# Moving the normalised stream and everything behind it in SBUF from byte 192 to byte 128 of a 512-byte line

## The chip, the cores and the metric

The kernel runs on one core of one Trainium2 chip. The metric is device time in microseconds (us), the median of several runs. Before the change it is 1628.47 us, the median of 3 runs (1627.74 to 1630.31). The profiled execution spans 1626.4 us from its first to its last instruction.

## What is computed

Two transformer-like blocks, one after the other, on 512 tokens of width 1024 in float32. The first has a gated delta rule, a sparse attention, a depthwise convolution, a cross attention to a memory of 256 tokens and an MLP. The second has two gated branches and a gated FFN. Cut to what matters:

```
h = rms_norm(x, norm_mix);  proj = h @ w_in                    # 1024 -> 2764 (+ padding)
x = x + concat(y_a, y_b, y_c) @ w_out
x = x + cross_attention(rms_norm(x, norm_cross), rms_norm(mem, norm_mem)) # wq, wkv, wo
x = x + square(relu(rms_norm(x, norm_mlp) @ mlp_w1)) @ mlp_w2  # 1024 -> 4096 -> 1024
h = rmsnorm(x, ln1_g);  proj = h @ w_in_2                      # 1024 -> 7168
x = x + (sigmoid(..) * (y_a @ w_out_a) + sigmoid(..) * (y_b @ w_out_b)) @ w_o
x = x + (silu(rmsnorm(x, ln2_g) @ w_ffn_gate) * (h @ w_ffn_up)) @ w_ffn_down  # 1024 -> 2816
return rmsnorm(x, final_g)
```

Nearly all of the arithmetic is the weight products `h @ w`.

## The kernel before

Activations lie transposed, channels on the 128 partitions and the 512 tokens along the row, so one tile of 128 channels is 512 floats, 2048 bytes of each partition. A weight matrix arrives in panels of 128 x 1024 floats. Each float is split in two parts of the type fp32r: `w_hi` holds the rounded value (ScalarE, `L1377`, `L1384`), `w_lo` the remainder (VectorE, `L1973`, `L1981`, and in the beginning GpSimd, `L553`). Activations are split in the same way, into `h_hi` and `h_lo`, `u_hi` and `u_lo`, and so on. A product of a 128 x 128 weight block and a tile is then three matmuls in `products` (`L627`): w_hi by hi, w_hi by lo, w_lo by hi. The weight block is the stationary operand (loaded by a LDWEIGHTS), the activation tile the moving one: 512 columns of 4 bytes stream past the array. TensorE runs these in the order in which they are written. In one place the roles are swapped: the values of the memory (`L692`) hold blocks of the normalised memory `m_hi`, `m_lo` as the stationary operand and stream 512 columns of the split weights.

`plan_memory` gives every buffer its byte offset within a partition by hand. `sb` puts a buffer at the counter `top[0]`, or at the offset that it is told. The first free byte, rounded up, is 1152, which is 2 * 512 + 128, and the buffers that follow are multiples of 512 bytes long for a while. So these begin at byte 128 of a 512-byte line: `raw` (1152), `w_lo` (9344), `w_hi` (25728), `x` (42112) and `const` (58496). `vec` (1280 bytes) and `eps` (32 bytes) shift what follows: `rstd`, `sqacc` and `sq` (71584) begin at byte 416 of a line, and so do `ub_hi` and `ub_lo`, which lie over `sq`. Behind `tok`, which ends at 77856 (byte 32 of a line), comes the line that the change touches. It sets `h0`, at which `h_hi` begins: 78016, which is byte 192 of a line. Everything after it is placed relative to `h0`, and nearly every length is a multiple of 512: `h_lo`, `y_hi`, `y_lo`, and behind `r0` all of `qkv`, `g_x`, `g_xt`, `proj`, `mem`, `m_hi`, `m_lo`, `n_hi`, `n_lo`, `ao_hi`, `ao_lo`, `u_hi`, `u_lo`, `ya_*`, `yb_*`, `mg_*`, `gates`, `s_t`, `f_hi`, `f_lo`, `f_t` begin at byte 192. Only what lies behind `c_y` (4352 bytes), that is `c_acc`, `c_t`, `c_m`, `xk`, `xv` and `small_w`, begins at byte 448.

The names and lines of the steps below: `products` L627 is the weight product; L692 the swapped one; L800 a plain float32 product of `proj` and `small_w`; `wo_part` multiplies the attention's output `ao_hi`, `ao_lo` by its weights through `products`; `mix_tile` runs the 58 blocks of one tile of the second block, two of which read `ub_hi` and `ub_lo`, the others `h_hi` and `h_lo`. L1125, L1134, L1113 are the cross attention's own matmuls.

Of the kernel before, what the change touches and what calls it, by code (L numbers as in the profile page):

```python
# [167 lines left out]
def plan_memory(nc, ctx):  # L168
# [3 lines left out]
    top = [0]  # L172

    def sb(name, cols, dt=F32, at=None):
        cols = -(-cols // 8) * 8
        if at is None:
            at = top[0]
            top[0] += cols * 4
        return nc.alloc_sbuf_tensor_at(name, [P, cols], dt, offset=at), at + cols * 4
# [20 lines left out]
    k.g_sq, _ = sb("g_sq", 2 * T, at=sq_end - 2 * T * 4)  # L200
    k.g_p, _ = sb("g_p", 2 * T, at=sq_end - 2 * T * 4)
    k.tok, _ = sb("tok", NTOK)
    top[0] += (192 - top[0]) % 512
    h0 = top[0]
    k.h_hi, _ = sb("h_hi", KT * T, F32R)
    k.h_lo, _ = sb("h_lo", KT * T, F32R)
# [2477 lines left out]
def program(nc, d, out):  # L2684
    with ExitStack() as ctx:
        k = plan_memory(nc, ctx)
        signals(nc, ctx, k)
        block = ctx.enter_context(nc.Block())

        @block.sync  # L2690
        def _(sp):
            sync_program(nc, k, d)
            for m in range(KT):
                sp.wait_ge(k.s_out_ready, m + 1)
                sp.dma_start(out[m * P:(m + 1) * P, :], til(k.x, m)).then_inc(k.s_out_sent, 16)
            sp.wait_ge(k.s_out_sent, 16 * KT)

        @block.gpsimd
        def _(pool):
            gpsimd_program(nc, k)  # L2700

        @block.scalar
        def _(act):
            scalar_program(nc, k, d)

        @block.vector
        def _(dve):
            vector_program(nc, k)

        @block.tensor  # L2710
        def _(pe):
            tensor_program(nc, k)
# [93 lines left out]
```

## Time and profile before

| | |
|---|---|
| median of 3 runs | 1628.47 us |
| profiled execution, span | 1626.4 us |
| TensorE matmul busy | 1595.6 us, 98% of the span |
| VectorE busy | 912.4 us, 56% |
| ScalarE busy | 684.1 us, 42% |
| GpSimd busy | 157.1 us, 10% |
| chain that ended last, by engine | TensorE 91%, VectorE 6%, DMA 1%, ScalarE 1% |
| granted TensorE clock, mean | 0.997 of full speed |

The time of one matmul's record is not what the matmul costs, because matmuls overlap: a 512-column one lasts some 390 ns in the records, while the next one starts some 229 ns after it. What a matmul costs in a dense stretch is the step from its start to the next start. It can be had from a chain row (length of the run divided by its count) or from the start times in the order of time.

### The profile page before, as it was taken

What the parts mean: (1) busy time and instruction counts of PE and PEld (TensorE: products, weight loads), DVE (VectorE), ACT (ScalarE), POOL (GpSimd) and SP (SyncE); (2) the same over time, 40 slices, a digit from 0 to 9 for tenths busy, and PEclk for the clock granted to TensorE, in tenths of its full rate; (3) what the DMA queues carried; (4) which work ended last, traced back from release to release, by engine and by line L of the source; (5) the groups of instructions that cost most, each with busy time, mean ns of one, the idle gap of its engine ahead of it and who ended that gap; (6) DMA issues with size and microseconds to landing.
All of it is one profiled execution on the core that took longest, in us unless ns stands there. A gap on an engine that the chain in (4) does not pass through costs nothing.

```text
span 1626.4 us, 21588 instructions
## 1 busy us (share of the span) xinstructions
PE 1595.6 (98%) x7524; PEld 1311.0 (81%) x7524; DVE 912.4 (56%) x1319; ACT 684.1 (42%) x996; POOL 157.1 (10%) x97
## 2 busy tenths in 40 slices
PE   6999999999999999999999999999999999999997
PEld 5888798788788888888888888888888888888886
DVE  4549799765664323444377666666455544444332
ACT  5735554554653213433244545554224434443221
POOL 3445486100000000000000000000000000000000
PEclk9999999999999999999999999999999999999999
DMA  7521100122123232233233333333322323222332
GB/s 286 165 78 65 52 1 2 65 86 96 40 91 103 91 103 90 90 104 103 59 105 106 93 93 93 93 93 104 104 90 91 104 90 102 91 93 86 99 97 77
DMA packets 45665, 149.50 MB, mean 92 GB/s; under 512 B 4784, under 2 KB 5936, under 8 KB 45616
## 3 DMA queue, kind: packets, MB, share of 16 engines
q1 hardware_dynamic: 42240, 139.90, 27.1%
q10 hardware_dynamic: 3376, 8.95, 1.5%
q8 instruction: 31, 0.51, 0.1%
q14 instruction: 18, 0.15, 0.0%
HBM read 146.47 MB, written 2.10 MB: 91 GB/s over the span
## 4 chain that ended last, share of the span: by engine, by line
PE 91%; DVE 6%; DMA 1%; ACT 1%; issue 0%; ACTq 0%; DVEq 0%; SPq 0%
PE acc L627 84%; DVE c_acc L2105 1%; DVE tok L2243 1%; DMA x<-xT 1%; DVE d_score_a L2246 1%; PE acc L938 1%; DVE d_score_b L2246 1%; PE acc L963 1%; PE acc L1113 0%; PE acc L1134 0%; DVE g_x L2229 0%; PE acc L800 0%; PE acc L702 0%; DVE w_lo L1973 0%; DVE x L2681 0%
## 5 line engine op out<-in xcount | busy, mean ns | idle before, releaser
L627 PE MATMUL acc<-h_hi,w_hi 128*128 128x512 f32 x1248 | 492.3, 394 | 1.4 <-issue 0.8
L627 PE MATMUL acc<-h_hi,w_lo 128*128 128x512 f32 x1248 | 491.6, 394 | 0.0
L627 PE MATMUL acc<-h_lo,w_hi 128*128 128x512 f32 x1248 | 488.7, 392 | 0.0
L1981 DVE TENSOR_TENSOR w_lo<-raw,w_hi 128x1024 fp32r<-128x1024 f32 (+2 forms) x241 | 281.5, 1171 | 81.7 <-ACT w_hi L1384 59.7
L1384 ACT ACTIVATE w_hi<-raw 128x1024 fp32r<-128x1024 f32 (+2 forms) x241 | 241.9, 1007 | 178.2 <-PE acc L627 86.4
L627 PEld LDWEIGHTS acc<-h_hi,w_hi 128*128 128x128 f32 x1248 | 234.8, 188 | 54.3 <-issue 3.8
L627 PEld LDWEIGHTS acc<-h_lo,w_hi 128*128 128x128 f32 x1248 | 234.9, 188 | 53.4 <-issue 1.0
L627 PEld LDWEIGHTS acc<-h_hi,w_lo 128*128 128x128 f32 x1248 | 234.9, 188 | 49.2
L627 PE MATMUL acc<-u_hi,w_hi 128*128 128x512 f32 x256 | 100.9, 394 | 0.0
L627 PE MATMUL acc<-u_hi,w_lo 128*128 128x512 f32 x256 | 100.4, 392 | 0.0
L2384 DVE TENSOR_TENSOR x<-x,acc 128x512 f32 x32 | 22.0, 688 | 139.2 <-PE acc L627 138.7
L627 PE MATMUL acc<-u_lo,w_hi 128*128 128x512 f32 x256 | 99.3, 388 | 0.0
L2651 DVE TENSOR_TENSOR f_t<-acc,rstd 128x512 f32<-128x512 f32 x44 | 30.4, 691 | 98.5 <-PE acc L627 98.3
L627 PE MATMUL acc<-f_hi,w_lo 128*128 128x512 f32 x176 | 69.3, 394 | 0.0
L627 PE MATMUL acc<-f_lo,w_hi 128*128 128x512 f32 x176 | 69.0, 392 | 0.0
L553 POOL TENSOR_TENSOR w_lo<-raw,w_hi 128x1024 fp32r<-128x1024 f32 x25 | 61.3, 2452 | 78.5 <-ACT w_hi L1377 78.2
L627 PE MATMUL acc<-f_hi,w_hi 128*128 128x512 f32 x176 | 68.3, 388 | 0.0
L1911 ACT ACTIVATE f_hi<-f_t 128x512 f32 x22 | 13.9, 632 | 116.5 <-DVE f_t L2657 116.5
L1825 ACT ACTIVATE u_t<-u_t 128x512 f32<-128x512 f32 x32 | 20.2, 632 | 93.9 <-DVEq L2526 88.8
L2523 DVE SCALAR_TENSOR_TENSOR u_t<-acc,rstd 128x512 f32<-128x512 f32 x28 | 19.4, 691 | 69.1 <-PE acc L627 69.1
L627 PEld LDWEIGHTS acc<-u_hi,w_lo 128*128 128x128 f32 x256 | 48.1, 188 | 11.3
L627 PEld LDWEIGHTS acc<-u_lo,w_hi 128*128 128x128 f32 x256 | 48.1, 188 | 10.8
(394 smaller groups left out, 2323.1 us busy)
## 6 DMA issues: line engine op xcount, KB each, us to landing
raw<-panels_a SPq DMA_DIRECT2D x112, 512.0 KB, 3.3
raw<-panels_b SPq DMA_DIRECT2D x68, 512.0 KB, 3.3
raw<-mix SPq DMA_DIRECT2D x48, 448.0 KB, 3.4
raw<-mix SPq DMA_DIRECT2D x16, 512.0 KB, 3.7
raw<-down SPq DMA_DIRECT2D x16, 384.0 KB, 3.2
raw<-down SPq DMA_DIRECT2D x16, 320.0 KB, 2.9
x<-xT ACTq DMA_DIRECT2D x4, 1024.0 KB, 9.5
x_rows<-xN ACTq DMA_DIRECT2D x2, 1024.0 KB, 8.6
```

Source lines behind the costliest of these rows:

```text
L553: TTn(lo, raw, hi.bitcast(F32), ALU.subtract).then_inc(k.s_split_done, 1)
L627: mm = e.matmul(out, w[:, w_at:w_at + wn], a, start=first and n == 0, stop=last and n == 2)
L938: e.matmul(k.ps[4 + u % 2][:, 0:(qt + 1) * P], k.d_q[r, (h // 2) * T + qt * P:(h // 2) * T + (qt + 1) * P], k.d_k[r, 0:(qt + 1) * P], star ...
L963: mm = e.matmul(k.ps[(7, 3)[qt % 2]][:, h * 64:(h + 1) * 64], k.d_pt[:, (u % 2) * T + t * P:(u % 2) * T + (t + 1) * P], k.d_v[:, t * 64:(t ...
L1384: A(k.w_hi[:, ahead.slot(w)], k.raw[:, ahead.unsplit(w)], ACT.Copy).then_inc(k.s_weights_hi, 1)
L1825: A(k.u_t[:, (2 + j % 2) * T:(3 + j % 2) * T], k.u_t[:, (j % 2) * T:(j % 2 + 1) * T], ACT.Square).then_inc(k.s_up_sq, 1)
L1981: TTn(lo, raw, k.w_hi[:, ahead.slot(w)].bitcast(F32), ALU.subtract).then_inc(k.s_split_done, 1)
L2105: ins = STT(out=out, in0=y, scalar=w, in1=out, op0=ALU.mult, op1=ALU.add)
L2246: replaced[qt] = link(e.match_replace(scores[qt], tok(TOK_M8 + 8 * qt - 8, 8), scores[qt], TAKEN))
L2384: TTn(x, x, k.ps[b][:], ALU.add).then_inc(k.acc_free[b], 1)
L2523: STT(out=til(k.u_t, j % 2), in0=k.ps[j % 2][:], scalar=0.0, in1=k.rstd[:], op0=ALU.max, op1=ALU.mult).then_inc(k.acc_free[j % 2], 1)
L2651: TTn(til(k.f_t, j + 2 * n), k.ps[b][:], k.rstd[:], ALU.mult).then_inc(k.acc_free[b], 1)
```

## The change

The counter is moved up to byte 128 of a line instead of byte 192 before `h_hi` is placed. `tok` ends at 77856, so `h_hi` begins at 77952 instead of 78016, and `h_hi` and all that is placed relative to it lie 64 bytes lower: what began at byte 192 of a line begins at 128, what began at 448 begins at 384. `raw`, `w_lo`, `w_hi`, `x`, `const`, `vec`, `rstd`, `sqacc`, `sq`, `tok` and the two `ub` tiles stay where they are. No instruction, wait, transfer or size changes.

```diff
@@ -200,7 +200,7 @@
     k.g_sq, _ = sb("g_sq", 2 * T, at=sq_end - 2 * T * 4)
     k.g_p, _ = sb("g_p", 2 * T, at=sq_end - 2 * T * 4)
     k.tok, _ = sb("tok", NTOK)
-    top[0] += (192 - top[0]) % 512
+    top[0] += (128 - top[0]) % 512
     h0 = top[0]
     k.h_hi, _ = sb("h_hi", KT * T, F32R)
     k.h_lo, _ = sb("h_lo", KT * T, F32R)
```

## Rows read from the trace of the kernel before

**Rows 1.** The chain that ended last, by engine, from the page.
```profile
PE 91%; DVE 6%; DMA 1%; ACT 1%; issue 0%; ACTq 0%; DVEq 0%; SPq 0%
```
**Rows 2.** The same chain in order of time: start us, us, what, how many.
```profile
456.59 350.88 PE acc L627 x1533
813.81 442.07 PE acc L627 x1929
1256.74 357.09 PE acc L627 x1560
```
**Rows 3.** L627 by stretches: us, PE busy (matmuls), PEld busy (loads), granted clock, DMA share, GB/s.
```profile
44.00:163.00 119.00, 97.61 (x416) 76.93 (x415) 1.00 0.30 101
163.00:325.00 162.00, 44.74 (x156) 28.02 (x154) 0.99 0.09 30
325.00:446.00 121.00, 92.93 (x388) 72.27 (x389) 1.00 0.22 73
446.00:806.00 360.00, 359.71 (x1571) 294.70 (x1570) 1.00 0.29 95
1245.00:1626.00 381.00, 368.52 (x1608) 301.59 (x1606) 0.99 0.29 92
```
**Rows 4.** Groups of matmul forms: count, busy us, mean record ns, idle before.
```profile
L627 PE MATMUL acc<-f_hi,w_lo 128*128 128x512 f32 x176 | 69.3, 394 | 0.0
L627 PE MATMUL acc<-f_lo,w_hi 128*128 128x512 f32 x176 | 69.0, 392 | 0.0
L627 PE MATMUL acc<-f_hi,w_hi 128*128 128x512 f32 x176 | 68.3, 388 | 0.0
L627 PE MATMUL acc<-ub_hi,w_hi 128*128 128x512 f32 x16 | 6.3, 397 | 0.0
```
**Rows 5.** TensorE in order of time, values of the memory (L692): start us, us, what.
```profile
27.66 0.40 PE L692 MATMUL acc<-w_hi,m_lo 128*128 128x512 f32 x1
...
29.76 0.39 PE L692 MATMUL acc<-w_hi,m_lo 128*128 128x512 f32 x1
```
**Rows 6.** TensorE in order of time, the attention's output product.
```profile
423.52 0.40 PE L627 MATMUL acc<-ao_hi,w_lo 128*128 128x512 f32 x1
...
425.62 0.40 PE L627 MATMUL acc<-ao_hi,w_lo 128*128 128x512 f32 x1
```
**Rows 7.** TensorE in order of time, the `ub` blocks of one `mix_tile`.
```profile
1060.64 0.40 PE L627 MATMUL acc<-ub_hi,w_hi 128*128 128x512 f32 x1
...
1062.04 0.40 PE L627 MATMUL acc<-h_hi,w_hi 128*128 128x512 f32 x1
```
**Rows 8.** The plain float32 product L800 on the chain: start us, us, what, count.
```profile
165.59 6.87 PE acc L800 x16
```
**Rows 9.** ScalarE and VectorE operations of 512 columns, grouped by line and form.
```profile
L1861 ACT ACTIVATE ub_hi<-s_t 128x512 fp32r<-128x512 f32 x8 | 5.1, 632 | 52.4 <-DVE s_t L2560 52.4
L1886 ACT ACTIVATE yb_hi<-s_t 128x512 f32 x8 | 5.1, 632 | 17.3 <-DVE s_t L2593 17.3
L1956 DVE TENSOR_TENSOR sqacc<-sqacc,sq 128x512 f32<-128x512 f32 x39 | 26.7, 686 | 5.3 <-ACT sq L1368 5.3
L2670 DVE TENSOR_TENSOR x<-x,acc 128x512 f32<-128x512 f32 x8 | 5.5, 687 | 24.0 <-PE acc L627 24.0
L2572 DVE TENSOR_TENSOR s_t<-s_t 128x512 f32<-128x512 f32 x8 | 5.5, 693 | 0.3
```
**Rows 10.** DMA issues: out<-in, queue, count, KB each, median us from issue to landing.
```profile
mem<-memT SPq DMA_DIRECT2D x2, 512.0 KB, 4.1
x_rows<-xN ACTq DMA_DIRECT2D x2, 1024.0 KB, 8.6
```

## The prediction

> **What bounds the kernel now.** Read the chain that ended last first. By engine it is TensorE for 91% of the span [rows 1]. In order of time, three unbroken runs of the weight product make up most of it: 1533, 1929 and 1560 matmuls, 5022 together, in 350.88 + 442.07 + 357.09 = 1150.0 us [rows 2]. In these stretches TensorE waits for nobody and its clock is the full one, 2.4 GHz [rows 3], so the time is the number of matmuls by the step from one start to the next. The last run gives this step: 357.09 / 1560 = 228.9 ns. The first gives the same, 350.88 / 1533 = 228.9. The middle one comes out at 229.2, with the `ub` blocks in it.
>
> 512 columns at 2.4 GHz are 213.3 ns, so each matmul takes 15.6 ns more than its columns. Under this excess is a pattern of three. In a triple of `products` the records last 388, 392 and 394 ns [rows 4], mean 391.3, which is 162.4 more than the mean step. Taking 162.4 off each gives steps of about 225.6, 229.6 and 231.6 ns. No semaphore wait makes them: the groups show idle 0.0. What is left is the streaming itself, beside which the next weight block is being read. The change alters one thing only, the byte at which the moving operand begins, so the question is whether this step follows it.
>
> **The change, part by part.** Nothing is added or removed: no instruction, no wait, no DMA. The terms are the following.
>
> 1. The weight product with 512 columns. The three long runs hold 5022 matmuls [rows 2]. Besides there are 416 from 44 to 163 us and 388 from 325 to 446, and 156 between 163 and 325 [rows 3]. The stretch 446 to 806 counts 1571 where the chain has 1533, the one from 1245 to 1626 counts 1608 for 1560; these are ramps at the ends of the same runs, and from the code the full count is 2016 blocks by 3 = 6048. Of them 16 blocks by 3 = 48 read `ub`, which does not move, so 6000 stream a moved operand. In 163 to 325 us the delta rule and the sparse attention set the pace, and L627 fills 44.74 us of 162; I count 60 of its 156 matmuls as covered by that work. On the path: 5940. If that cover were gone, 60 matmuls at some 4 ns would add 0.3 us.
>
> The step at the new place is not in the trace as such, so I bound it by the nearest rows. There are three places where fp32r matmuls with 512 columns run at another step than 228.9:
>    - L692 streams the split weights, which begin at byte 128 of a line, past blocks that begin at 192: the change's moving start, with the two starts 64 bytes apart in the other direction. From 27.66 to 29.76 us there are 9 steps, 2.10 / 9 = 233.3 ns [rows 5].
>    - The `ub` blocks stream from byte 416 past weights at 128. From 1060.64 to 1062.04 there are 6 steps, 1.40 / 6 = 233.3 ns, give or take 2 for the rounding of the times [rows 7]; their first record is 397 ns [rows 4] against the 388 to 394 elsewhere.
>    - The output product of the attention streams from byte 192 past 128, the very geometry of the 228.9. From 423.52 to 425.62 there are 9 steps: 233.3 ns again [rows 6], and after an interruption it falls back to the ordinary pattern.
>
>    So one pace, 233.3, is found at two other starts, and 228.9 at the present one alone, where it is the better of two steady states. I take 233.3, the row of L692, as it is the only one whose moving operand begins at byte 128. The term: (233.3 - 228.9) * 5940 = 4.4 ns * 5940 = 26.1 us. Bounds: above, the first `ub` record, 397 ns less 162.4 = 234.6, and with rounding 236: 7.1 * 5940 = 42 us. Below, a gain cannot be excluded. The near end is that every step becomes the short one of the triple, 225.6: -3.3 * 5940 = -20 us. The far end is a step without the excess: L800, where plain float32 takes 6.87 / 16 = 429.4 ns [rows 8], would be two passes of 214.7 if its columns are streamed twice, and 214.7 - 228.9 = -14.2 ns gives -84 us. L800 is another type, far from these rows, and I give that end little.
>
> 2. The memory's products, 96 with 256 columns (L627) and 48 with 512 (L692, where now the stationary operand moves, to byte 128 too). They wait for the splitting of the weights in the first 42 us. 144 matmuls at up to 4.4 ns are 0.6 us; hidden, taken as 0.
>
> 3. The other engines. ScalarE writes `ub_hi` at byte 416 and `yb_hi` at byte 192 in the same 632 ns [rows 9]. VectorE adds at 416 in 686 ns, at 128 in 687 and at 192 in 693 [rows 9]. So a start costs these at most 1%, and as 6% of the chain is VectorE [rows 1], some 98 us, that is within 1 us either way; I take 0. Elsewhere they are covered by TensorE, and a longer TensorE step only widens the cover.
>
> 4. DMAs into moved buffers: the memory (4.1 us) and the token rows (8.6 us) [rows 10]. 64 bytes in the target change none of the sizes. The weight stream lands in `raw`, which stays. Taken as 0, at most 0.5 us either way, in the first 42 us.
>
> The sum against the profiled execution: 1626.4 + 26.1 = 1652.5 us. The median stands 2.1 us above the profiled span, so the forecast is 1654.6 us.
>
> **The rivals.** (a) The forecast, the pace of 233.3: 1654.6, its own range 1641 (a half of the matmuls change) to 1668 (step 235.6). Against it: in L692 the two operands' places are exchanged, not merely moved, and [rows 6] shows that the place alone does not fix the pace.
>
> (b) The start does not matter. The excess could be the alternation of loads and matmuls as such, and the change of pace in [rows 5] to [rows 7] could come from what ran just before them, as in [rows 6]. For it: ScalarE's and VectorE's indifference [rows 9]. Against it: the `ub` blocks stand amid thousands of steady matmuls and leave the pace. It gives 1628.5, within 3 us. [...]
>
 The place is every step of L627, the price is the difference to the short step, -3.3 ns or -20 us, so 1608.9. It decides as soon as more matmuls lose a meeting than gain one. For it: the steps within one triple differ by 6 ns at equal sizes [rows 4], so single events of a few ns exist and can vanish. Against it: the two other starts that the trace shows are both slower. [...]
>
> **How the numbers follow.** (a) 0.50, (b) 0.22, (c) 0.28. The predicted time is that of (a). The measurement can tell from no change about 0.2%, here 3.3 us, so slower is 0.50, same 0.22, faster 0.28. The range reaches down to 1608, through (b) to the near end of (c), and up to 1668. Left out are gains beyond the short step (0.10) and steps over 235.6 (0.06).
>
> **What would show it.** In the profile after, the last long run of L627 on the chain, divided by its count: 233.3 for (a), 228.9 for (b), 226 or less for (c). The records of the `f` triple should go to about 396 each in (a), stay at 388, 392 and 394 in (b). The `ub` blocks, which do not move, should keep their records. ScalarE's 632 and VectorE's 686 to 693 ns should stay. The prediction is wrong if the pace falls, or if the span changes while the step stays.

## The result and the profile after

The changed kernel takes 1619.6 us, the median of 5 runs (1617.76 to 1621.14), against 1628.47 us, the median of 5 runs of the kernel before (1627.74 to 1630.31). The ratio is 0.9941, with a 95% interval from 0.9929 to 0.9953. The change is a gain of 0.6%, some 9 us. The forecast had a loss of 26 us.

The chain in order of time, after (start us, us, what, how many), answers to [rows 2]:

```profile
457.81 347.53 PE acc L627 x1533
811.67 438.13 PE acc L627 x1929
1250.67 353.67 PE acc L627 x1560
```

The counts are the same, and each run is shorter: by 3.35, 3.94 and 3.42 us, 10.71 together. The last one gives 353.67 / 1560 = 226.7 ns a step, where it was 228.9. The groups of matmul forms (count, busy us, mean record ns, idle before) show that the three records no longer differ, against [rows 4]:

```profile
L627 PE MATMUL acc<-f_hi,w_lo 128*128 128x512 f32 x176 | 68.5, 389 | 0.0
L627 PE MATMUL acc<-f_hi,w_hi 128*128 128x512 f32 x176 | 68.5, 389 | 0.0
L627 PE MATMUL acc<-f_lo,w_hi 128*128 128x512 f32 x176 | 68.5, 389 | 0.0
L627 PE MATMUL acc<-ub_hi,w_hi 128*128 128x512 f32 x16 | 6.4, 398 | 0.0
```

388, 392 and 394 became 389 three times. The `ub` tiles, which did not move, stayed near their 397, at 398.

The balance by stretches: the first long run begins 1.22 us later than before (457.81 against 456.59). The three runs bring 10.71. Between them nothing changes. Behind the last, the profile after has 0.89 us more. 1.22 - 10.71 + 0.89 = -8.6, the difference of the spans (1617.8 and 1626.4). So 2.1 us of what the long runs give went elsewhere. Outside the long runs, most of them ahead of the first, the prediction counts 918 more matmuls on the path, worth 2.0 us at 2.2 ns a step, and next to nothing of that arrived either: from the first run of 48 products on the chain (it starts at 42.19 us before, at 43.50 after) to the first long run it is 414.40 us before and 414.31 after. Three places can be named. The first two are stretches at a lower clock. The windows of the changed kernel (us, then busy time of PE, PEld, DVE, ACT and POOL, then the granted clock, DMA share, GB/s) have the clock at 0.72 in one stretch of 12 us and at 0.63 at the very end:

```profile
178.00:190.00 12.00, 12.00 (x55) 9.74 (x55) 5.24 (x9) 5.09 (x10) 4.51 (x3) 0.72 0.26 87
1604.00:1617.00 13.00, 4.23 (x26) 3.73 (x24) 6.22 (x10) 2.18 (x3) 0.00 (x0) 0.63 0.43 161
```

and in the kernel before the first of them was

```profile
178.00:190.00 12.00, 12.00 (x63) 9.41 (x62) 6.14 (x11) 6.02 (x12) 3.96 (x3) 0.86 0.24 82
```

63 matmuls before, 55 after, in the same 12 us. Counted from that first run of 48, the chain is 0.76 us ahead of the kernel before at the products that begin at 172.45 us before and 173.00 after, and 0.47 us behind it at those of 181.59 and 183.37: 1.23 us lost in this stretch. The second place is the end: the eight small matmuls of L1345 took 1.17 us before, at a granted clock of 1.00, and 2.09 after, at 0.50. The third is the first load: the first matmul starts at 11.56 us before and at 12.54 after.

### The profile page after: what moved, and what is told of

It reads as the page before. It is cut to its first block, busy times and chain, and to the rows that moved or that the text cites. A ratio compares the mean times of both kernels' runs of the same rounds, so it can differ in the third digit from the quotient of the medians.

```text
span 1617.8 us, 21588 instructions
## 1 busy us (share of the span) xinstructions
PE 1585.0 (98%) x7524; PEld 1311.5 (81%) x7524; DVE 914.2 (57%) x1319; ACT 684.3 (42%) x996; POOL 156.8 (10%) x97
## 4 chain that ended last, share of the span: by engine, by line
PE 91%; DVE 5%; DMA 2%; ACT 1%; issue 0%; ACTq 0%; DVEq 0%; SPq 0%
PE acc L627 84%; DVE c_acc L2105 1%; DVE tok L2243 1%; DMA x<-xT 1%; DVE d_score_a L2246 1%; PE acc L938 1%; DVE d_score_b L2246 1%; PE acc L963 1%; PE acc L1113 0%; PE acc L1134 0%; DVE g_x L2229 0%; PE acc L800 0%; PE acc L702 0%; PE acc L811 0%; DMA raw<-panels_a 0%
## 5 line engine op out<-in xcount | busy, mean ns | idle before, releaser
L627 PE MATMUL acc<-h_hi,w_hi 128*128 128x512 f32 x1248 | 491.7, 394 | 1.4 <-issue 0.8
L627 PE MATMUL acc<-h_hi,w_lo 128*128 128x512 f32 x1248 | 486.6, 390 | 0.0
L627 PE MATMUL acc<-h_lo,w_hi 128*128 128x512 f32 x1248 | 486.6, 390 | 0.0
L627 PEld LDWEIGHTS acc<-h_hi,w_hi 128*128 128x128 f32 x1248 | 234.9, 188 | 52.6 <-issue 4.1
L627 PEld LDWEIGHTS acc<-h_hi,w_lo 128*128 128x128 f32 x1248 | 234.7, 188 | 49.3
L627 PEld LDWEIGHTS acc<-h_lo,w_hi 128*128 128x128 f32 x1248 | 234.9, 188 | 48.4 <-issue 1.0
L627 PE MATMUL acc<-u_hi,w_hi 128*128 128x512 f32 x256 | 99.6, 389 | 0.0
L627 PE MATMUL acc<-u_lo,w_hi 128*128 128x512 f32 x256 | 99.6, 389 | 0.0
L627 PE MATMUL acc<-u_hi,w_lo 128*128 128x512 f32 x256 | 99.6, 389 | 0.0
L627 PE MATMUL acc<-f_hi,w_lo 128*128 128x512 f32 x176 | 68.5, 389 | 0.0
L627 PE MATMUL acc<-f_hi,w_hi 128*128 128x512 f32 x176 | 68.5, 389 | 0.0
L627 PE MATMUL acc<-f_lo,w_hi 128*128 128x512 f32 x176 | 68.5, 389 | 0.0
L627 PEld LDWEIGHTS acc<-u_lo,w_hi 128*128 128x128 f32 x256 | 48.1, 188 | 10.0
L627 PEld LDWEIGHTS acc<-u_hi,w_lo 128*128 128x128 f32 x256 | 48.1, 188 | 10.0
```

What stands on the lines that cost most here:

```text
L627: mm = e.matmul(out, w[:, w_at:w_at + wn], a, start=first and n == 0, stop=last and n == 2)
```

## The experiments

All of them move buffers alone; no instruction differs. Two bytes name a kernel: where in a 512-byte line the weights (`w_lo`, `w_hi`) begin, and where the normalised stream and all behind it. Their difference, stream minus weights, is called the distance. The kernel before has 128 and 192, distance +64; the changed one 128 and 128, distance 0.

The changed kernel alone already speaks against the reading that the moving operand's own byte decides. L692 streams the weights from byte 128 in both kernels; what moved there is the stationary operand, from 192 to 128. TensorE in order of time (start us, us, what), after:

```profile
29.21 0.39 PE L692 MATMUL acc<-w_hi,m_hi 128*128 128x512 f32 x1
...
31.02 0.39 PE L692 MATMUL acc<-w_hi,m_lo 128*128 128x512 f32 x1
```

8 steps in 1.81 us are 226 ns, where [rows 5] had 233.3, from the same moving start. These are the last nine matmuls of the first of L692's four groups of twelve, and the best of them. Each group follows a wait for `w_lo` (0.97, 0.71, 0.77 and 0.76 us), and its steps are uneven: from the second start to the last they average 228 to 233 ns in the four groups after, and 233 to 234 in those before. So L692 is a hint and no more; the long runs have to decide. Three theories were left: the distance between the two starts; "moving start" in the sense that 192 is bad and 128 good for the stream; and "evenness", each operand best at a multiple of 128.

**Both moved to 192.** The kernel `w192_h192`:

```diff
-    base = (nc.sbuf_base + 63) // 64 * 64
+    base = nc.sbuf_base + (192 - nc.sbuf_base) % 512
...
-    top[0] += (128 - top[0]) % 512
+    top[0] += (192 - top[0]) % 512
```

> The normalised stream stays at byte 192 of a line as in the kernel before, and all buffers ahead of it (raw, both halves of the weights, x, const, and with them the ub tiles) move up by 64 bytes, so that the weights too begin at 192. Nothing else changes. Theory 'distance' (the step of a weight product depends only on how far the moving operand's start lies behind the weights' start within 512 bytes; here 0 as in the changed kernel): step 226.7 ns, span 1616 to 1619 us, some 9 us below the kernel before. Theory 'moving start' (byte 128 is good in itself, 192 is not): step 228.9 ns, span about 1626 us. Theory 'evenness' (each operand read best from a multiple of 128 bytes): both are off it, step 228.9 or more, 1626 us or more.

Measured: 1616.1 us, ratio 0.9913 (0.9897 to 0.993). Its last long run:

```profile
1248.56 353.67 PE acc L627 x1560
```

That is 226.7 ns, to the hundredth of a microsecond the run of the changed kernel, with the stream at the very byte that it has in the kernel before. Neither "moving start" nor "evenness" allows it. What counts is the distance.

**The stream at 0, 64 and 256, the weights at 128.** In each, one number differs from the changed kernel, as here for `w128_h64`:

```diff
-    top[0] += (128 - top[0]) % 512
+    top[0] += (64 - top[0]) % 512
```

> Weights at byte 128, the normalised stream and all behind it at byte 0 of a line: distance -128. 'Evenness' and a rule that a line's very start is best: step 226.7 ns, about 1618 us. 'Distance': another pace than 226.7, since only the distance 0 gives it; by the 233.3 ns that the distance -64 had in the memory's product, about 233 ns and 1618 + 6.6 x 5.94 = 1657 us. 'Moving start' says nothing about 0.

> Weights at byte 128, the stream at byte 64: distance -64, the distance that the memory's product L692 had in the kernel before, when it took 233.3 ns. 'Distance': 233.3 ns, 1618 + 6.6 x 5.94 = 1657 us. 'Evenness': as in the kernel before, 228.9 ns and 1628 us, since 64 is off 128 just as 192 is.

> Weights at byte 128, the stream at byte 256: distance +128. 'Evenness': 226.7 ns and 1618 us. 'Distance': if the step grows with the distance, 226.7 at 0 and 228.9 at +64 go on to 231.1 ns and 1618 + 4.4 x 5.94 = 1644 us; if positive distances only change one event in three, it stays between 226.7 and 233.3.

Measured: 1652.93 us, ratio 1.0135 (1.0118 to 1.0152), for the stream at 0; 1656.31 us, 1.0156 (1.0137 to 1.0176), at 64; 1651.5 us, 1.0137 (1.012 to 1.0154), at 256. The last long run of each on the chain, in this order:

```profile
1276.11 362.52 PE acc L627 x1560
```

```profile
1280.83 364.01 PE acc L627 x1560
```

```profile
1272.03 362.52 PE acc L627 x1560
```

232.4, 233.3 and 232.4 ns. "Evenness" wanted 226.7 at 0 and 256 and is out. "Distance" named 233.3 and 1657 us for -64 and got both. The expectation of some 233 ns and 1657 us at -128 was up to 1 ns and 4 us too high, and a linear rise to 231.1 ns at +128 was too low. The last long run is not the whole story of the stream at 0, though. The first one of `w128_h0` was

```profile
462.67 357.69 PE acc L627 x1533
```

which is 233.3 ns, at the same clock of 1.00, where the same run of `w128_h256` took 356.23 us, 232.4 ns. So within one kernel, at one distance, the pace can change, and why it does was not found. In the `w128_h64` kernel the roles in L692 make its distance +64, and there it is fast again: 

```profile
28.58 0.39 PE L692 MATMUL acc<-w_hi,m_hi 128*128 128x512 f32 x1
...
30.19 0.39 PE L692 MATMUL acc<-w_lo,m_hi 128*128 128x512 f32 x1
```

7 steps in 1.61 us, 230 ns, against the 233.3 of the weight product in the same kernel. With the roles exchanged the sign of the distance turns, and the pace goes with it. Here the four groups of L692 agree: all average 230 ns, against 233 to 234 in the kernel before, where L692 has the distance -64.

**Both at 0, and the opposite side of the line.** `w0_h0` and `w128_h384` are made with the same two lines.

> Weights and the normalised stream both begin at byte 0 of a line (the first buffer is moved up to 1536, the stream to a line's start): distance 0 as in the changed kernel, and every row of 512 bytes lies within one line. 'Distance': 226.7 ns in the steady runs and 1616 to 1620 us, like the changed kernel and the one with both at 192. If straddling two lines costs anything of its own, this kernel is faster than both, below 226 ns and below 1612 us.

> Weights at byte 128, the stream at byte 384: distance 256, half a line. The distances -128 and +128 gave the same mean, 232.4 ns. 'Distance' with a period of 512 bytes: not 226.7; from its neighbours 232 to 234 ns and 1650 to 1660 us. With a period of 256 bytes: the same as distance 0, 226.7 ns and 1618 us.

Measured: 1618.68 us, ratio 0.9936 (0.9919 to 0.9952), and 1616.45 us, ratio 0.9921 (0.9905 to 0.9938). Both have the same last run; this is that of `w128_h384`:

```profile
1249.29 353.67 PE acc L627 x1560
```

So a weight block whose rows, 512 bytes each, lie within one line gains nothing over one whose rows straddle two. And +256 has the pace of 0, so the distance counts modulo 256, as far as this one pair shows, and not 512: the wrong one of the two expectations for 384 was the one with a period of 512. It also fits that -128 and +128 agree in their last long runs.

**Distances that are no multiple of 64.** `w128_h160` and `w128_h96`, later `w128_h224`.

> Weights at byte 128, the stream at byte 160: distance +32. If the step changes smoothly with the distance, halfway between 226.7 (0) and 228.9 (+64): 227.8 ns, 1624 us. If the memory is read in units of 64 bytes and a start inside a unit costs one more: more than 228.9 ns, 1630 us or above. If only units of 64 bytes count and the start within one does not: 226.7 ns, 1618 us.

> Weights at byte 128, the stream at byte 96: distance -32. Smooth: halfway between 226.7 (0) and 233.3 (-64), 230 ns, 1638 us. Units of 64 bytes with an additional one for a start inside: like -64 or above, 233 ns, 1656 us or more. Only whole units: 233.3 or 226.7.

> Weights at byte 128, the stream at byte 224: distance +96, between +64 (228.9 ns) and +128 (232.4). Every distance that was not a multiple of 64 gave 233.3 (+32 and -32). If the multiple of 64 is what makes the better paces: 233.3 ns and 1656 us. If the step rises with a growing distance: about 230.7 ns and 1641 us.

Measured: 1656.37 us, ratio 1.0168 (1.0151 to 1.0185); 1654.39 us, 1.0156 (1.0139 to 1.0173); 1655.89 us, 1.0164 (1.0148 to 1.0179). The long runs:

```profile
1278.19 363.99 PE acc L627 x1560
```

```profile
1278.34 364.00 PE acc L627 x1560
```

```profile
1277.52 364.01 PE acc L627 x1560
```

Three times 233.3 ns. A smooth rise is out: 32 bytes beside the best distance is already as bad as anything measured. A rule that a multiple of 64 makes the better paces got +96 right, but it does not hold by itself: -64 is such a multiple and has 233.3 ns.

The steps by distance, from the last long run of each kernel:

| distance, modulo 256 | kernels (weights, stream) | step, ns | median, us |
|---|---|---|---|
| 0 | 128, 128; 192, 192; 0, 0; 128, 384 | 226.7 | 1616.1 to 1619.6 |
| +32 | 128, 160 | 233.3 | 1656.4 |
| +64 | 128, 192 (before) | 228.9 | 1628.5 |
| +96 | 128, 224 | 233.3 | 1655.9 |
| 128 | 128, 0; 128, 256 | 232.4 | 1652.9; 1651.5 |
| 192 (-64) | 128, 64 | 233.3 | 1656.3 |
| 224 (-32) | 128, 96 | 233.3 | 1654.4 |

**The unmoved `ub` tiles brought to distance 0.** They lie at 416, distance 288, which is +32 modulo 256.

```diff
+    top[0] += (128 - top[0]) % 512
     k.rstd, a = sb("rstd", T)
```

> The changed kernel with rstd, sqacc, sq and with them the two ub tiles moved from byte 416 to byte 128 of a line, so that ub too has distance 0 from the weights. 'Distance': the six ub steps per tile, 233.7 ns each in the changed kernel, fall to 226.7, 48 x 7 = 0.34 us in all and one or two steps behind each group with them: 0.4 to 0.6 us below the changed kernel, too little for the time to tell, but plain in the trace. 'The ub blocks are slower for another reason' (the tile changes, the wait ahead of them): they stay at 233.

Measured: 1615.73 us, ratio 0.992 (0.9907 to 0.9934). The groups and the middle long run, the one with the `ub` blocks:

```profile
L628 PE MATMUL acc<-ub_hi,w_hi 128*128 128x512 f32 x16 | 6.2, 389 | 0.0
```

```profile
807.91 437.56 PE acc L628 x1929
```

The record fell from 398 to 389 ns and the run from 438.13 us to 437.56, 0.57 us, as "distance" said. So it holds for the weight product with both of its moving tiles, the moved ones and `ub`; L692 follows it in the order of its paces, roughly.

**The changed kernel again**, beside `ub128`:

> The changed kernel once more, beside the others of this call: 226.7 ns in the steady runs and 1617 to 1621 us, ratio about 0.994. If the two variants with the same step that measured 1616.1 and 1616.5 are faster for a reason, it stays some 2 us above them; if not, it comes out with them.

Measured: 1618.31 us, ratio 0.9933 (0.992 to 0.9947). Its interval overlaps those of `ub128`, `w192_h192`, `w0_h0` and `w128_h384`, so none of them can be told from it by time. Its L1345 took 1.17 us, where the first profile of the same program had 2.09, so the loss at the end is not owed to the change. The traces of `ub128` and `w192_h192` differ from it mainly ahead of the first long run, which begins at 454.04 and 455.73 us there, and in the clock from 178 to 190 us: `w192_h192` has

```profile
178.00:190.00 12.00, 12.00 (x71) 9.46 (x69) 7.05 (x12) 6.20 (x12) 5.59 (x5) 1.00 0.25 87
```

71 matmuls where the changed kernel had 55. That dip was 0.72 in one profile of the changed kernel and 0.86 in the other, so the same program shows it at more than one depth. What makes it was not tested.

**Only `w_lo` moved.**

```diff
     k.raw, _ = sb("raw", RAW * PANEL)
+    top[0] += 64
     k.w_lo, _ = sb("w_lo", SPLIT * PANEL, F32R)
+    top[0] += 448
     k.w_hi, _ = sb("w_hi", SPLIT * PANEL, F32R)
```

> The changed kernel with w_lo alone moved by 64 bytes, to byte 192: the distance to w_hi stays 0, that to w_lo becomes -64. One weight block in three is read at the bad distance. If the weight block that is being loaded beside the stream counts (w_lo is loaded while the lo tile streams), the step of the matmul h_lo by w_hi is the long one; if the block that the stream is multiplied with counts, it is the step of h_hi by w_lo. The triple takes 680 + 6.7 = 686.7 ns if the three steps are independent, so 1618 + 13 = 1631 us; up to 700 ns and 1656 us if one bad load throws all three out.

Measured: 1643.81 us, ratio 1.0085 (1.007 to 1.01). Its last long run and its groups:

```profile
1268.33 360.56 PE acc L629 x1560
```

```profile
L629 PE MATMUL acc<-f_hi,w_lo 128*128 128x512 f32 x176 | 70.0, 397 | 0.0
L629 PE MATMUL acc<-f_lo,w_hi 128*128 128x512 f32 x176 | 69.0, 392 | 0.0
L629 PE MATMUL acc<-f_hi,w_hi 128*128 128x512 f32 x176 | 68.5, 389 | 0.0
```

231.1 ns a step, 693.4 a triple, halfway between the two expectations of 686.7 and 700. One weight block in three at a bad distance costs 13.4 ns of the triple, two thirds of what three cost. The longest record is that of `f_hi` by `w_lo`, by 8 ns over the undisturbed 389, but the one ahead of it, beside which `w_lo` is loaded (in a triple of `h` this load starts at 1300.32 us, the matmul of `h_lo` by `w_hi` at 1300.31), is longer too, by 3. The steps say the same. In order of time ten triples of `h` run from 1299.85 to 1306.78 us; their steps average 235 ns for `h_hi` by `w_lo`, 228 for `h_hi` by `w_hi` and 230 for `h_lo` by `w_hi`. The long step is the one that the expectation named for the block in use, and at 235 it is longer than the 233.3 of a kernel with all blocks at -64, while its neighbours rise by 1 to 3 ns over 226.7. So the steps are not independent, and the run speaks more for the block in use than for the block being loaded. It does not settle it: whether a delay of the load shows only in the next matmul was not measured.

## Why the prediction was wrong

**What bounds the kernel: right.** TensorE's long runs and their step carry the result: 5022 * 2.2 = 11.0 us against the measured 10.71 of the long runs. The prediction's full count gives more, 5940 * 2.2 = 13.1 us, against 8.6 of the span: the 918 matmuls outside the long runs gave almost nothing that reached the span, and the start and the end took 2 us more.

The 213.3 ns for 512 columns agree to 0.1 ns with an estimate from a run. [rows 3] gives the clock only as 1.00 of full speed; the columns per ns are in the trace of the changed kernel. The memory's product with 256 columns has the distance 0 there (start us, us, what):

```profile
21.91 0.28 PE L627 MATMUL acc<-m_hi,w_hi 128*128 128x256 f32 x1
...
27.19 0.28 PE L627 MATMUL acc<-m_hi,w_lo 128*128 128x256 f32 x1
```

44 steps in 5.28 us are 120.0 ns, where 512 columns take 226.7. So 256 columns more take 106.7 ns, 2.4 columns per ns, and 512 alone, an estimate from these two steps, 213.4. At the other distances this product has other steps too, 118.0 ns in the kernel before and 113.4 in `w128_h64`, so the order of the table holds for 512 columns and not for 256.

**Term 1, the choice of the row: the step that failed.** The prediction asked for a row with the stream beginning at byte 128, found L692, and took its 233.3 ns. It noted that the two starts there are "64 bytes apart in the other direction", named the exchange of the operands as what speaks against it, and yet let the moving byte decide. The pace of L692 is that of the distance -64, and `w128_h64`, which brings the weight product to this distance, has just the 233.3 ns and the 1656 us. The row was read rightly and laid on the wrong variable: the changed kernel has the distance 0, for which the trace of before had no row. That was an operation not shown, to be bounded from both sides. The `ub` row was at distance 288, or +32, where 233.3 is right too. Three rows at one value looked like agreement, and two of them were other distances, each bad for itself.

**The third row, [rows 6], was another thing.** There the distance was +64 and the pace 233.3 for a while. It showed that one distance can have two paces, as `w128_h0` shows for -128. This remains unexplained; the long runs of before show 228.9 alone, where no `ub` is in them. The changed kernel does not reach its own pace in this place at once either: from 424.76 to 427.07 us its ten steps after the interruption average 231 ns, and only later come the 226.7. So the pace of a short group behind a wait, and [rows 5] and [rows 6] are such groups, is a weak price for a long run.

**The rivals.** (c), faster, with 0.28, was the right sign and named the right condition, both beginning at the same byte. Its price was 3.3 ns a step and 20 us, and its sign a step of 226 or less. The step fell by 2.2 ns, since all three steps went to 226.7 rather than to the shortest, 225.6, and 4.5 of the 13.1 us that this makes did not arrive, in part for the clock and the start. The best pace measured, 226.7, is still 13.3 ns above the estimate of 213.4 for its columns. Whether meetings of two reads in one part of the memory are the mechanism was not shown: the runs show the dependence on the distance, that 256 counts as 0, and that it is TensorE's own two operands that it is between. (b), no effect of the start, is refuted: 32 bytes beside the distance 0 the time was 35 to 40 us longer. The distance between TensorE's two operands alone moves its step from 226.7 to 233.3 ns.

**Term 2: too small to see.** The steps of L692 fell from 233 to 234 ns to an average of 228 to 233, but it waits for the weights there, 3.2 us in its four groups after, and nothing came of it.

**Term 3: right.** ScalarE and VectorE, after, against [rows 9]:

```profile
L1861 ACT ACTIVATE ub_hi<-s_t 128x512 fp32r<-128x512 f32 x8 | 5.1, 634 | 51.6 <-DVE s_t L2560 51.6
L2572 DVE TENSOR_TENSOR s_t<-s_t 128x512 f32<-128x512 f32 x8 | 5.5, 693 | 0.3
```

**Term 4: within the scatter, with too narrow a bound.** The memory took 5.2 us to land and the token rows 9.5, against 4.1 and 8.6 [rows 10], and the first matmul started 1 us later; I had allowed 0.5. Over the kernels of this study the first matmul starts between 11.6 and 12.9 us without order by the place of the stream, and the transfer of `x`, which most of them leave in its place, varies from 8.9 to 10.3 us. So it is scatter, not the change.

**The range**, 1608 to 1668 us, held the time, because it was drawn down to the near end of rival (c). The forecast's own range, 1641 to 1668 us, did not hold it, and the sign was wrong. The chance of 0.28 for faster would have been larger had the rows been ordered by distance: then all of them would have stood beside the question and none upon it.

## What to carry to other kernels

Where a dense stream of fp32r matmuls runs at more than its columns' time (0.417 ns each by the estimate above) without any wait, try the moving and the stationary operand at the same byte modulo 256 in their rows; it costs a line in the memory plan, and 32 bytes beside it cost 2.9% of this product's step. It was measured for 512 columns and a new weight block at every matmul; with 256 columns the step was 120.0 ns at distance 0 and 118.0 at +64. When a row of the profile is to price a new layout, write down first in which variables it differs from the case at hand (each operand's own place, their difference, their roles), for a row with one of them right is no measurement of it. And several rows that agree on a number say little if each of them lies in another case.

## What the runs showed of the hardware

- The step of an fp32r matmul of 128 x 128 by 512 columns, back to back at a granted clock of 1.00, depended on the distance of the two operands' starts modulo 256 bytes (that 256 counts as 0 was tried at one place, +256, and -128 against +128). In the last long run of each kernel it was 226.7 ns at 0, 228.9 at +64, 232.4 at 128, 233.3 at +32, +96, -64 and -32. At the distance 0 the step of 256 columns was 120.0 ns, 106.7 less than that of 512; by this difference 512 columns alone are an estimated 213.4 ns, and even the best has 13.3 ns on top. With 256 columns the order was another: 120.0 ns at 0, 118.0 at +64 and 113.4 at -64.
- The absolute place did not matter: with both at 0, at 128 and at 192 the last long run took 353.67 us each time.
- A distance does not fix the pace fully: at -128 the first long run of `w128_h0` had 233.3 ns and the last 232.4, at +64 a short group had 233.3 [rows 6] and the long runs 228.9, and at 0 the ten steps behind an interruption averaged 231 ns.
- It is signed: +64 and -64 differ by 4.4 ns, and the same order shows with the two operands' roles exchanged: L692 averaged 230 ns at +64 and 233 to 234 at -64.
- VectorE and ScalarE took the same time to within 1% at all these places: with 512 columns ScalarE's write of `ub_hi` 632 to 634 ns, VectorE's three operations of [rows 9] 685 to 688 and 692 to 693.
